# A two-layer DiT on one core: norm-gated matmul chunks over both halves, squares by block, two copiers of the turns, a shorter opening, and the last weight split ahead of the hidden product

**Trace summary.** One profiled execution on the slowest core, in us unless ns is written; L12 is line 12 of the kernel. 1 busy time (PEld: TensorE's weight loads), 2 busy tenths in 40 slices (PEclk: granted clock), 3 DMA queues, 4 the chain that ended last, 5 costly groups with the idle time before them and its releaser, 6 DMA issues.

```text
span 2668.9 us, 35772 instructions
## 1 busy us (share of the span) xinstructions
PE 2429.7 (91%) x12864; PEld 1972.1 (74%) x12865; DVE 1838.4 (69%) x1970; ACT 1399.6 (52%) x1330; POOL 0.7 (0%) x8
## 2 busy tenths in 40 slices
PE   5998889798999997978887999999999999999997
PEld 2796567575887785966776777878787878787876
DVE  1477989554332334768954888888888787878886
ACT  2323643334333324446344676767676767677664
POOL 0000000000000000000000000000000000000000
PEclk9999999898999997989987999999999999999999
DMA  8332013222434232630443898989899989999994
GB/s 277 112 122 99 1 48 110 95 95 91 129 126 141 85 98 85 221 111 22 153 156 115 307 355 317 357 320 346 326 346 330 346 329 343 328 334 341 328 351 160
DMA packets 338951, 557.53 MB, mean 209 GB/s; under 512 B 9920, under 2 KB 177600, under 8 KB 338880
## 3 DMA queue, kind: packets, MB, share of 16 engines
q1 hardware_dynamic: 338880, 556.57, 59.8%
HBM read 555.49 MB, written 1.05 MB: 209 GB/s over the span
## 4 chain that ended last, share of the span: by engine, by line
PE 68%; DVE 20%; issue 5%; ACT 4%; DMA 1%; DVEq 1%; SPq 0%; ACTq 0%
PE ps L1307 55%; PE ps L1585 7%; DVE w_lo L1216 5%; DVE conv L966 4%; DVE w_lo L803 2%; DMA ada_first<-in_w_ada 1%; PE ps L1546 1%; DVE x L1240 1%; PE ps L1386 1%; DVE nbias L1010 1%; PE ps L1570 1%; DVE prob L1026 1%; ACT h_hi L551 1%; ACT normed L548 1%; DVE prob_more L1026 1%
## 5 line engine op out<-in xcount | busy, mean ns | idle before, releaser
L1216 DVE TENSOR_TENSOR w_lo<-moe_raw,w_hi 128x2048 fp32r<-128x2048 f32 x252 | 567.0, 2285 | 29.5 <-ACT w_hi L731 26.2
L731 ACT ACTIVATE w_hi<-moe_raw 128x2048 fp32r<-128x2048 f32 x216 | 413.7, 1919 | 140.9 <-PE ps L1307 96.7
L1307 PE MATMUL ps<-w_hi,xe_hi 128*128 128x512 f32 x1008 | 399.6, 396 | 18.1 <-DVE w_lo L1216 13.1
L1307 PE MATMUL ps<-w_lo,xe_hi 128*128 128x512 f32 x1008 | 393.8, 391 | 0.0
L1307 PE MATMUL ps<-w_hi,xe_lo 128*128 128x512 f32 x1008 | 393.6, 390 | 0.0
L1307 PE MATMUL ps<-h_hi,w_hi 128*128 128x512 f32 (+1 forms) x864 | 329.7, 382 | 66.2 <-DVE w_lo L803 43.8
L803 DVE TENSOR_TENSOR w_lo<-raw,w_hi 128x2048 fp32r<-128x2048 f32 x106 | 242.4, 2289 | 213.3 <-ACT w_hi L488 213.3
L1216 DVE TENSOR_TENSOR w_lo<-raw,w_hi 128x2048 fp32r<-128x2048 f32 x126 | 288.6, 2291 | 65.2 <-ACT w_hi L731 35.4
L1307 PE MATMUL ps<-h_lo,w_hi 128*128 128x512 f32 (+1 forms) x864 | 320.1, 370 | 0.0
L1307 PE MATMUL ps<-h_hi,w_lo 128*128 128x512 f32 (+1 forms) x864 | 319.3, 370 | 0.0
L488 ACT ACTIVATE w_hi<-raw 128x2048 fp32r<-128x2048 f32 x106 | 202.3, 1909 | 171.0 <-PE ps L1307 170.8
(11 more groups left out here) (262 smaller groups left out, 3531.6 us busy)
## 6 DMA issues: line engine op xcount, KB each, us to landing
moe_raw<-in_w_moe_down SPq DMA_DIRECT2D x126, 1024.0 KB, 7.0
moe_raw<-in_w_moe_gate SPq DMA_DIRECT2D x108, 1024.0 KB, 7.0
raw<-in_w_moe_up SPq DMA_DIRECT2D x108, 1024.0 KB, 7.0
raw<-in_w_in SPq DMA_DIRECT2D x44, 1024.0 KB, 5.1
ada_raw<-in_w_ada SPq DMA_DIRECT2D x37, 1024.0 KB, 5.7
raw<-in_w_moe_gate SPq DMA_DIRECT2D x18, 1024.0 KB, 7.2
moe_raw<-in_w_moe_up SPq DMA_DIRECT2D x18, 1024.0 KB, 7.3
ada_first<-in_w_ada SPq DMA_DIRECT2D x11, 1024.0 KB, 11.7
```

Of the source, the lines that this page charges most:

```text
L731: nc.scalar.activation(moe_parts(slot_)[0], moe_slot(slot_), ACT.Copy).then_inc(hi_done, 1)
L1216: V.tensor_tensor(lo, moe_slot(slot_), hi.bitcast(f32), ALU.subtract).then_inc(lo_done, 1)
L1307: ins = mm(out, lhs, rhs, start=first and a == 0, stop=last and a == len(parts) - 1)
```

**Starting point.**

| | before |
|---|---|
| median of 3 runs | 2669.51 us (2668.06 to 2669.59) |
| profiled execution | 2670.67 us, span 2668.9 us |
| PE busy | 2429.7 us (91%) |
| DVE busy | 1838.4 us (69%) |
| ACT busy | 1399.6 us (52%) |
| chain that ended last | PE 68%, DVE 20%, issue 5%, ACT 4%, DMA 1% |
| DMA | 557.53 MB, mean 209 GB/s |
| layer 0 and 1 up to the router | to about 1450 us of the span |
| nine expert passes | about 1450 us to 2640 us, 130.87 us each |

**Reference program.**

```python
for l in range(2):
    sh1, sc1, gt1, sh2, sc2, gt2 = split(silu(c) @ w_ada[l] + b_ada[l], 6)
    p = modulate(rmsnorm(x, g_mix[l]), sh1, sc1) @ w_in[l]      # q, k, v, conv, gates
    a = attention(rope(rmsnorm(q)), rope(rmsnorm(k)), v) @ w_attn_o[l]
    z = silu(layernorm(depthwise_conv31(u1 * sigmoid(u2)))) @ w_conv_o[l]
    x = x + gt1 * ((sigmoid(ga) * a + sigmoid(gc) * z) @ w_out[l])
    h = modulate(rmsnorm(x, g_ffn[l]), sh2, sc2)
    x = x + gt2 * (swiglu(h) if l == 0 else top2_of_8_swiglu(h))  # dense 2816; experts 3584
return rmsnorm(x, g_final)
```

**Patch.**

- The first matmul chunk behind a norm runs over input blocks first and its two column halves second.
- In the dense down projection of layer 0, squares of x for the next norm are taken and added block by block; the down chunks wait for the hidden values by half.
- The attention turns (transposes of q and k) are copied out of PSUM by ScalarE and VectorE alternately.
- Ahead of layer 0 eight ada chunks are handled in place of eleven, loaded two to a transfer; the other three go beside kv, the turns and gc.
- In an expert's round VectorE makes the last split (j = 5) before the hidden product, no longer after it.

The diff, cut to its core:

```diff
...
 ADA = NMOD * D // CC
-ADA_PHASES = {"ag_a": 0, "q": 2, "kv": 4, "ag_b": 5, "attn_o": 7, "ga": 9, "conv_o": 11}
-ADA_FIRST = ADA - 13
-ADA_SLOTS = 4
+ADA_FIRST = 8
+ADA_TURNS = 15
+ADA_PHASES = ({"ag_a": 8, "q": 10, "kv": 12, "ag_b": 13, "attn_o": 16, "ga": 18, "gc": 20, "conv_o": 22},
+              {"ag_a": 11, "q": 13, "kv": 15, "ag_b": 16, "attn_o": 18, "ga": 20, "conv_o": 22})
+ADA_EARLY = ("ag_a", "q", "kv", "ag_b")
+X_AFTER = 3
...
-        ada_first_row = at("ada_first_row", r5, [P, 2, CC])
-        ada_first = at("ada_first", r3, [P, ADA_SLOTS, CHUNK])
+        ada_first_row = at("ada_first_row", r6 + 4 * KB, [P, 2, CC])
+        ada_late_row = at("ada_late_row", r1 + 92 * KB, [P, CC])
+        ada_first = at("ada_first", r2, [P, ADA_FIRST // 2, KT, 2 * CC])
...
                 if BASE[name, l] == 0:
                     for j in range(ADA_FIRST):
-                        if j >= ADA_SLOTS:
-                            sp.wait_ge(ada_done, j - ADA_SLOTS + 1)
-                        ada_load(0, j, ada_first[:, j % ADA_SLOTS, :], ada_first_loaded[j % ADA_SLOTS])
-                        if j == ADA_FIRST - 3:
+                        if j % 2 == 0:
+                            sp.dma_start(ada_first[:, j // 2], A["w_ada"][0].rearrange("(t p) c -> p t c", p=P)[:, :, ds(j * CC, 2 * CC)]).then_inc(
+                                ada_first_loaded[j // 2], 16)
+                        if j == ADA_FIRST - 1:
                             load(name, l, 0, wait=False)
-                        if j == ADA_SLOTS - 1:
+                        if j == 1:
                             sp.dma_start(x[:, :, 0:SEQ], A["x_t"].rearrange("(k p) t -> p k t", p=P)).then_inc(x_loaded, 16)
                             sp.dma_start(x[:, :, SEQ:TOK], A["ctx_t"].rearrange("(k p) t -> p k t", p=P)).then_inc(x_loaded, 16)
-                        if j != 1:
+                        if j != 0:
...
+                if (name, l) == ("ag_b", 0):
+                    sp.wait_ge(ada_done, ADA_TURNS)
+                    ada_load(0, ADA_TURNS, ada_raw[:], ada_loaded)
...
+            def down_square(l, k):
+
+                act.wait_ge(evac[k % 2], BASE["ffn_down", l] // 2 + 2 * (k // 2 + 1))
+                if k >= 2:
+                    act.wait_ge(sq_used, l // 2 * (KT - 1) + max(k - 2, 1))
+                nc.scalar.activation(ff_sq[:, k % 2, :], x[:, k, :], ACT.Square).then_inc(sq_done, 1)
 
...
@@ -617,9 +636,11 @@
 
 
                 for g, (kind, t, a) in enumerate(turn_groups(l)):
-                    act.wait_ge(turn_done, turn_base(l) + g + 1)
-                    dst = q_fm[:, 4 * a:4 * a + 4, t * P:(t + 1) * P] if kind == "q" else k_fm[:, :, t * P:(t + 1) * P]
-                    nc.scalar.activation(dst, ps[:, 6 + g % 2, :].rearrange("p (b c) -> p b c", b=4), ACT.Copy).then_inc(turn_copied, 1)
+                    if (l, g) == (0, 2):
+                        ada_copy(ADA_TURNS, "early")
+                    if g % 2 == 0:
+                        act.wait_ge(turn_done, turn_base(l) + g + 1)
+                        nc.scalar.activation(turn_out(g, l), ps[:, 6, :].rearrange("p (b c) -> p b c", b=4), ACT.Copy).then_inc(turn_copied[0], 1)
...
                     phase("ffn_up", l, e_up)
-                    phase("ffn_down", l, none)
+                    def e_down(i, n, s):
+                        if s == 1 and i >= 1:
+                            down_square(l, i - 1)
+                    for k in range(KT):
+                        phase("ffn_down", l, e_down, k, k + 1)
+                    down_square(l, KT - 1)
...
-                if scale == 1:
+                if nrm == 0:
...
+                for g in range(1, len(turn_groups(l)), 2):
+                    dve.wait_ge(turn_done, turn_base(l) + g + 1)
+                    V.tensor_copy(turn_out(g, l), ps[:, 7, :].rearrange("p (b c) -> p b c", b=4)).then_inc(turn_copied[1], 1)
+                if l == 0:
+                    ada_add(ADA_TURNS, 5)
...
-                    def e_down(i, n, s, b):
-
-                        if s == 1:
-                            dve.wait_ge(mm_done, n + 1)
-                            add_to_x(5, i, 2 * b).then_inc(evac[b], 2)
+                    def add_down_square(k):
+
+                        dve.wait_ge(sq_done, (2 * l + 2) * KT + k + 1)
+                        own.wait()
+                        ins = V.tensor_tensor(acc[:], ff_sq[:, 0, :] if k == 1 else acc[:], ff_sq[:, k % 2, :], ALU.add)
+                        ins.then_inc(sum_done if k == KT - 1 else sq_used, 1)
+                        if k < KT - 1:
+                            dve.wait_ge(sq_used, l // 2 * (KT - 1) + k)
 
                     phase("ffn_up", l, e_up)
-                    phase("ffn_down", l, e_down)
+                    for k in range(KT):
+                        n = BASE["ffn_down", l] + 2 * k
+                        split(n + 1, 1)
+                        split(n + 2, 0)
+                        dve.wait_ge(mm_done, n + 2)
+                        add_to_x(5, k, 2 * (k % 2)).then_inc(evac[k % 2], 2)
+                        if k >= 2:
+                            add_down_square(k - 1)
+                    add_down_square(KT - 1)
...
                     turned(hc - 1)
                     for j in range(2, 6):
                         moe_split(nn, j, j - 2)
-                        if j == 4:
-                            hidden(hc, nn + 4)
+                    hidden(hc, nn + 4)
...
+                def block(s, a, k, hi, lo):
+                    c = slice(a * P, (a + 1) * P)
+                    return three(ps[:, 2 * s + a, 0:T], [(hi[:, k, c], xh[:, k, 0:T]), (hi[:, k, c], xl[:, k, 0:T]),
+                                                         (lo[:, k, c], xh[:, k, 0:T])], k == 0, k == KT - 1)
+
                 def run(i, n, s, hi, lo, block_ready=None):
+                    if block_ready and s == 0:
+                        for k in range(KT):
+                            block_ready(k)
+                            for a in range(2):
+                                ins = block(s, a, k, hi, lo)
+                        return ins
                     for a in range(2):
-                        c = slice(a * P, (a + 1) * P)
                         for k in range(KT):
-                            if block_ready and s == 0 and a == 0:
-                                block_ready(k)
-                            ins = three(ps[:, 2 * s + a, 0:T], [(hi[:, k, c], xh[:, k, 0:T]), (hi[:, k, c], xl[:, k, 0:T]),
-                                                                (lo[:, k, c], xh[:, k, 0:T])], k == 0, k == KT - 1)
+                            ins = block(s, a, k, hi, lo)
...
+                    if (l, g) == (0, 4):
+                        ada_turn(ADA_TURNS, "early", 5)
...
-                    pe.wait_ge(gu_ready, COUNT["ffn_up", l] // 2 + 1)
                     n0 = BASE["ffn_down", l]
                     with pe.Fori(0, KT // 2) as ii:
                         for b in range(2):
                             pe.wait_ge(evac[b], ii * 2 + n0 // 2)
                             for s in range(2):
                                 pe.wait_ge(lo_done, ii * 4 + (n0 + 2 * b + s + 1))
+                                pe.wait_ge(gu_ready, (FT // 2 if s else (FT // 2 + 1) // 2) + 1)
...
```

More of the change, by code:

```diff
@@ L193, in build @@
         ff_silu = at("ff_silu", r1 + FT * 4 * KB, [P, 2, TOK])
+        ff_sq = at("ff_sq", r1 + FT * 4 * KB, [P, 2, TOK])
         ada_raw = at("ada_raw", r1 + 94 * KB, [P, CHUNK])
-        ada_first_row = at("ada_first_row", r5, [P, 2, CC])
-        ada_first = at("ada_first", r3, [P, ADA_SLOTS, CHUNK])
+        ada_first_row = at("ada_first_row", r6 + 4 * KB, [P, 2, CC])
+        ada_late_row = at("ada_late_row", r1 + 92 * KB, [P, CC])
+        ada_first = at("ada_first", r2, [P, ADA_FIRST // 2, KT, 2 * CC])
         w_hi_3 = at("w_hi_3", top, [P, CHUNK], f32r)
@@ L256, in build @@
         cs_zeroed, cs_done = sem("cs_zeroed"), sem("cs_done")
-        ada_first_loaded = [sem(f"ada_first_loaded{a}") for a in range(ADA_SLOTS)]
+        ada_first_loaded = [sem(f"ada_first_loaded{a}") for a in range(ADA_FIRST // 2)]
         ada_loaded, ada_done, ada_copied, ada_turned, mods_done = (sem(n) for n in ("ada_loaded", "ada_done", "ada_copied", "ada_turned", "mods_done"))
+        sq_used = sem("sq_used")
         sq_done, sum_done, ms_done, std_done = (sem(n) for n in ("sq_done", "sum_done", "ms_done", "std_done"))
@@ L264, in build @@
         qk_sq, qk_ss, qk_std, qk_ready = (sem(n) for n in ("qk_sq", "qk_ss", "qk_std", "qk_ready"))
-        turn_done, turn_copied = sem("turn_done"), sem("turn_copied")
+        turn_done, turn_copied = sem("turn_done"), [sem("turn_copied_act"), sem("turn_copied_dve")]
         score_done, nbias_done, exp_done, prob_done = (sem(n) for n in ("score_done", "nbias_done", "exp_done", "prob_done"))
@@ L294, in ada_row, with ada_place @@
         def ada_row(b):
```

(70 more changed lines are left out.)

**After the run.** The edit saved 2.7% of the run time.

The changed kernel takes 2597.11 us (median of 4 runs, 2596.32 to 2598.34) against 2669.05 us before (2668.06 to 2669.59): 71.9 us less, a ratio of 0.9732 with a 95% interval of 0.9718 to 0.9745. The forecast was 2607 us, within 2588 to 2636.

A forecast was written before the change was run, and what follows sets the result against it. The prediction took chains passing between engines to bound each changed place. Its terms, 25 + 15 - 4 + 17 + 4 + 5, summed to 62 us saved, so 2607 us, with a range of 2588 to 2636 us.

The forecast's parts named there:

- the experts: Expert rounds: splitting before the hidden product removes TensorE's 0.33 us stall and pipeline refill; 22 to 32 us, counted as 25.
- the first chunks behind a norm: Seven chunks following norms: less matmul work remains after the norm, 3 to 4 us saved each, less in layer 1; 17 us.
- The opening: Ahead of layer 0: three chunks and their waits leave a DMA-bound stretch, and fewer turns follow; 15 us saved.
- The three chunks for the mod vectors: Later phases: the three chunks moved out of the opening cost 4 us beside other work.
- Copying the turns by two engines: Attention turns: their chain keeps its length, so 0 us gained.
- The down projection: Layer 0's dense down projection: the wait before it goes, 4 us; one square and one add left before the mean, 5 us.

**Why the prediction was right in its direction and its total, and where its terms were off.**

The time moved as forecast, by 71.9 us where 62 were expected, and inside the stated range. That the total came within 10 us is partly luck: the experts were forecast 14 us too low and the first chunks behind a norm about 6 us too high.

In what follows a lead is how much earlier the same ScalarE instruction starts in the changed kernel. Each lead comes from one trace, and two kernels with the same code ahead of the experts differ there by up to 3 us, so small steps of it are weak evidence.

- **Main cause of the outcome.** In the experts VectorE made the hidden product (silu of the gate values times the up values) before the round's last weight split (the subtraction that gives a chunk's low part), and so first waited for the last up matmul; TensorE then stood at the second down chunk. With the split made first, and nothing else changed, the kernel took 2629.46 us for 2669.22: 39.8 of the 72 us. With the loads of the changed kernel issued 2.3 to 2.6 us later the time stayed (2599.47), so it is not the loads. With 0.6 us of extra VectorE work ahead of the split it stayed too (2598.86), and with 1.8 us TensorE's gap was back and the kernel took 2646.91. The time at which the last split ends decides.
- **The step that was mis-sized: 25 us for the experts.** The mechanism was the one forecast. The stall had been taken as 0.33 us, from the chain's shown end of the up matmuls, 1830.47. That end includes the tail of a pipelined matmul; the first down matmul had started at 1830.29. Between starts the stall is 0.81 - 0.23 = 0.58 us, and the restart and small remains make it 0.71 us in a round, where 0.4 to 0.6 were forecast. 54 rounds give 38 us. The forecast chose 25, low in its band, since the loads already filled 0.98 of a round at 356 GB/s. That was no limit: the changed rounds moved 372 GB/s in the mean of four with TensorE waiting for nothing, and no ScalarE wait on a load stood in the waits of those rounds before.
- **The opening, 15 us for three chunks fewer:** 14.4 us measured, from 62.71 to 48.31 us for the first step of the first norm. Right.
- **The three chunks for the mod vectors that moved to later phases, 4 us lost:** the lead fell from 18.4 us at the end of the q phase to 17.5 behind the attention and 16.5 ahead of conv_o (the product behind the convolution). That is 2 us, no more than such readings vary by chance, and no run took this part alone. Beside kv nothing was lost (18.4 still stood there), and the chain before has 10.60 us of VectorE's convolution behind that phase. Copying the turns by two engines was forecast at nothing; the same leads do not speak against it, and no run tested it.
- **The first chunks behind a norm, 17 us:** the second mis-sized term. With the old block order put back alone the kernel took 2608.38 us, 11.3 more. The forecast saw that the second chunk's split comes about 4 us behind the norm, and still counted 3 to 4 us for each wide chunk; only the very first reached that, with 4.0. The others gave 1.1 to 2.5, those of layer 1 1.5 and nothing, and layer 1's very first lost 1.2 us: TensorE, finished early, idled for 2.84 us and ran the next 48 matmuls in 8.74 us instead of 5.94, at a granted clock of 0.63 instead of 1.00. The forecast counted the work that is left behind the norm; what ended last was the next chunk's split, and then the clock.
- **The down projection, 4 us for the wait ahead of it and 5 for the squares behind it:** 12 us measured, as the lead grew from 22.1 to 34.1. The wait ahead of it went (4.0 us). The mean begins 33.3 us earlier where the last down matmul is 27.8 us earlier, so one square and one add instead of the whole sum give 5.5 us. The forecast left out 1.6 us within the phase and 0.8 in the mean itself. Before, TensorE idled 4 us and the following 3.8 us had a granted clock of 0.62; after, with no idle time, 1.00. The 8 matmuls of the mean took 1.07 us where they had taken 1.88; the clock was 1.00 up to them (1000 to 1010 us), and before it was 0.77 (1030 to 1043 us) and then 0.50 (1043 to 1050 us). No run took this part alone.

Ahead of the experts the terms sum to 37 us forecast against 33 measured; in the experts 25 against 39 to 40.

**What to carry to other kernels.**

Where an in-order engine makes both a product that needs the other engine's newest result and a preparation that does not, make the preparation first: it fills the wait. Size a stall from the starts of the neighbouring instructions and the pace between them, not from shown ends or from the idle time in brackets, and multiply last: 0.25 us of misreading in a round was 14 us here. When TensorE is let finish a chunk early, ask what it waits for next; if that is a fixed chain, the gain ends there, and an idle stretch of a few microseconds can cost a second time through the clock, 2.8 us here.

**What the runs showed of the hardware.**

- Loads of 1 MB ran at 372 GB/s in the mean of four rounds of 16.81 us (357 to 387 in each, with a DMA share of 0.98 to 1.02), where the same stream at a slower pace showed a share of 0.98 to 1.00 at 354 to 358 GB/s. A share near 1 did not mark saturation.
- Short idle times of TensorE were followed by a lower clock. After 4 us of idle the next 3.8 us had a granted clock of 0.62 on average, after 2.84 us of idle the next 9 us had 0.63: part at 1.2 GHz, part at 2.4.
- The same idle time did not always do it. With three extra additions in each round TensorE idled 1.46 us ahead of the second round of an expert; behind it the clock fell to 0.77 over 7.5 us in one expert and stayed at 1.00 in the one before. By the length of the 24 matmuls that follow (7.4 us or 5.8) it fell in six of nine experts, which costs 1.6 us each time.
- In the shortened opening of the changed kernel the stretch from 16 to 57 us had a clock of 0.51, where the kernel before, whose TensorE also waited for loads there, had 1.00 over the same stretch. Yet the first chunk lost nothing to it: the split of the second chunk's weights, from 63.44 to 65.73 us, ended last.
